# The norm of the next block moved from ahead of the recurrence's chunks to between them, and inverse images ahead of the x transfer

### What is the reference?

```python
h = modulate(rms_norm(x, norm1_g), shift1, scale1)          # over D_MODEL = 1024
proj = h @ w_in                                             # q, k, v, beta, decay, gates
qkv = silu(causal_conv(dn_qkv))                             # 4 taps
# per chunk and head: L is lower triangular, 128x128 here (64 in the reference)
T = triangular_solve(L + eye, eye)                          # inverse
u = T @ (v * beta);  w = T @ (kb * exp(gc))
def step(state, ...):                                       # one chunk after the other
    v_new = u_c - w_c @ state
    o_c = q_c @ state + a_c @ v_new
    state = state * d_c + k_c.T @ v_new
# then attention, out norm, branch products, x + gate1 * (merged @ w_out), and a SwiGLU of width 2816
```

### What was edited?

In `stage_a` of blocks 1 and 2 nothing of the next norm is left; its squares and adds come after the first chunk of `stages_c_b`, its sums and its spread in the second, its scaling after the third, after the fourth and behind the last key products. The norm of block 1, made at the end of block 0, stays where it was. `end_inverse` moves into the last unit of `stage_a`, ahead of `channel_out`, and the queue stores and loads the inverses before it loads x. `keys_state` and `residual` of the first chunk move ahead of the levels that merge the inverse.

```diff
@@ -512,17 +512,17 @@
                     load_unit(g)
                     if g - RING >= 2:
                         load_slab(g - RING)
-                    if u == KVT - 1 and b < NB - 1:
-
-                        sp.wait_ge(unit_done, KVT * (b + 1))
-                        sp.wait_ge(ba_prod, b + 1)
-                        load_x(b + 1, 0, 4)
-                        load_x(b + 1, 4, 8)
                 if 0 < b < NB - 1:
                     store_inverses(b - 1)
                     load_inverses(b - 1)
+                if b < NB - 1:
+
+                    sp.wait_ge(unit_done, KVT * (b + 1))
+                    sp.wait_ge(ba_prod, b + 1)
+                    load_x(b + 1, 0, 4)
+                    load_x(b + 1, 4, 8)
             for g in range(G_ATQ + RING, len(STREAM)):
-                if g == G_ATQ + RING + 2:
+                if g == G_ATQ + RING + 1:
                     store_inverses(NB - 2)
                     load_inverses(NB - 2)
                 if g == G_FILL + 5:
@@ -581,10 +581,12 @@
             for b in range(NB):
                 if b:
                     sweep_bases(pool, b - 1, 0, BASE - 1)
-                if b < NB - 1:
-                    norm_power(b + 1)
+                if b == 0:
+                    norm_power(1)
                 for t in range(NT):
                     key_root(NT * b + t)
+                    if t == 1 and 0 < b < NB - 1:
+                        norm_power(b + 1)
 
             def attention_power(t):
                 n = slice(HEADS if t == 0 else 0, HEADS + KV_HEADS)
@@ -767,6 +769,8 @@
 
                         act.wait_ge(kv_prod, NT * (b - 1))
                         act.wait_ge(f_ready, NT * b)
+                    if b and u == KVT - 1:
+                        end_inverse(b - 1)
                     channel_out(n, n, DN_HEADS + u, bank(n % 2), BLK)
                     if u == 0:
                         act.wait_ge(ba_prod, b + 1)
@@ -781,12 +785,8 @@
                         keep_rows(ADA_FIRST + 2 * b)
                 channel_tanh(KVT * b + KVT - 1, block_channel(KVT * b + KVT - 1), BLK)
                 keep_rows(ADA_FIRST + 2 * b + 1)
-                if b < NB - 1:
-                    norm_squares(b + 1, range(2))
-                if b:
-                    end_inverse(b - 1)
-                if b < NB - 1:
-                    norm_squares(b + 1, range(2, KD))
+                if b == 0:
+                    norm_squares(1)
 
             def keys_squares(b, t):
 
@@ -862,7 +862,6 @@
 
             def stages_c_b(b):
                 c = NT * b
-                norm_some(b + 2, 0)
                 keep_x(c)
                 keep_x2(c)
                 for t in range(NT):
@@ -875,9 +874,12 @@
                         keep_x2(c + t + 1)
                     keys_squares(b + 1, t)
                     keys_decayed(b + 1, t)
-                    if t < 2:
-                        norm_some(b + 2, t + 1)
+                    if t == 0 and b + 2 < NB:
+                        norm_squares(b + 2)
+                    if t >= 2:
+                        norm_some(b + 2, t - 2)
                 decay_ratios(b + 1, NT - 1)
+                norm_some(b + 2, 2)
 
             clear_images()
             stage_a(0)
@@ -1262,9 +1264,9 @@
                     if u == 5:
                         modulation(ADA_FIRST + 2 * b)
                 silu(KVT * b + KVT - 1, block_channel(KVT * b + KVT - 1), BLK)
-                if b < NB - 1:
-                    norm_adds(b + 1)
-                    norm_mean(b + 1)
+                if b == 0:
+                    norm_adds(1)
+                    norm_mean(1)
                 modulation(ADA_FIRST + 2 * b + 1)
 
             def keys_norms(b, t):
@@ -1339,11 +1341,12 @@
 
             def stages_c_b(b):
                 c = NT * b
-                norm_some(b + 2, 0)
+                residual(c)
                 merge_t(c)
                 merge_u(c)
                 for t in range(NT):
-                    residual(c + t)
+                    if t:
+                        residual(c + t)
                     if t:
                         key_products(b + 1, t - 1)
                     if t < NT - 1:
@@ -1352,9 +1355,14 @@
                     update_state(c + t)
                     if t < NT - 1:
                         merge_u(c + t + 1)
-                    if t < 2:
-                        norm_some(b + 2, t + 1)
+                    if t == 0 and b + 2 < NB:
+                        norm_adds(b + 2)
+                    if t == 1 and b + 2 < NB:
+                        norm_mean(b + 2)
+                    if t >= 2:
+                        norm_some(b + 2, t - 2)
                 key_products(b + 1, NT - 1)
+                norm_some(b + 2, 2)
 
             stage_a(0)
             stage_b_alone(0)
@@ -1699,9 +1707,9 @@
                     if u == 5:
                         ada_product(ADA_FIRST + 2 * b)
                         decay_sums(b)
-                if b < NB - 1:
-                    norm_stat(b + 1)
-                    norm_spread(b + 1)
+                if b == 0:
+                    norm_stat(1)
+                    norm_spread(1)
                 ada_product(ADA_FIRST + 2 * b + 1)
 
             def turn_features(b, t):
@@ -1807,13 +1815,14 @@
 
             def stages_c_b(b):
                 c = NT * b
+                keys_state(c)
                 level_x(c)
                 level_y(c)
                 level_x2(c)
                 level_u(c)
                 for t in range(NT):
-                    keys_state(c + t)
                     if t:
+                        keys_state(c + t)
                         key_grams(b + 1, t - 1)
                     if t < NT - 1:
                         level_x(c + t + 1)
@@ -1823,9 +1832,13 @@
                     turn_features(b + 1, t)
                     if t < NT - 1:
                         level_x2(c + t + 1)
+                    if t == 1 and b + 2 < NB:
+                        norm_stat(b + 2)
                     state_products(c + t)
                     if t < NT - 1:
                         level_u(c + t + 1)
+                    if t == 1 and b + 2 < NB:
+                        norm_spread(b + 2)
                 key_grams(b + 1, NT - 1)
 
             for k in range(ADA_FIRST):
```

### Where does the old version spend its time?

One profiled execution on the slowest core, in us unless ns is written; L12 is line 12 of the kernel. 1 busy time (PEld: TensorE's weight loads), 2 busy tenths in 40 slices (PEclk: granted clock), 3 DMA queues, 4 the chain that ended last, 5 costly groups with the idle time before them and its releaser, 6 DMA issues.

```text
span 1095.9 us, 15285 instructions; the slowest of 8 cores (1092.3 to 1095.9 us)
## 1 busy us (share of the span) xinstructions
PE 852.5 (78%) x5675; PEld 721.9 (66%) x5675; DVE 569.6 (52%) x1164; ACT 460.8 (42%) x1032; POOL 207.1 (19%) x255
## 2 busy tenths in 40 slices
PE   2349845977399973789779785667988889999997
PEld 1126634645377643677459675556988779999997
DVE  2065555376445665455853445881226665455554
ACT  2145346433456343454343254435333344444442
POOL 1000001284000770003830011523440000000000
PEclk9969875899569986579889687688898979999999
DMA  9613340233400435003335100224234435555553
GB/s 267 217 39 116 116 153 0 81 113 131 119 1 11 130 111 156 37 1 97 116 92 158 58 1 20 60 66 107 78 97 130 137 101 187 178 191 177 189 177 115
DMA packets 57515, 118.61 MB, mean 108 GB/s; under 512 B 30432, under 2 KB 31584, under 8 KB 55392
## 3 DMA queue, kind: packets, MB, share of 16 engines
q1 hardware_dynamic: 56864, 117.59, 35.1%
q10 hardware_dynamic: 576, 0.04, 0.0%
HBM read 113.42 MB, written 4.19 MB: 107 GB/s over the span
## 4 chain that ended last, share of the span: by engine, by line
PE 59%; DVE 16%; issue 9%; ACT 8%; DMA 4%; DVEq 3%; POOL 1%; SPq 1%; ACTq 0%; POOLq 0%
PE ps L1640 29%; PE ps L1741 6%; PE ps L2041 6%; DMA w_raw<-in_wstream 3%; PE ps L1600 2%; DVE acc L1193 2%; PE ps L1612 2%; DVE inv_c L435 2%; ACT t_sq L798 1%; PE ps L1658 1%; DVE tmp_c L432 1%; PE ps L1733 1%; PE ps L1859 1%; DVE h_lo L1108 1%; DVE xs L1101 1%
## 5 line engine op out<-in xcount | busy, mean ns | idle before, releaser
L1640 PE MATMUL ps<-h_hi,w_hi 128*128 128x256 f32 (+2 forms) x800 | 270.0, 337 | 15.9 <-DVE w_lo L1068 14.2
L1640 PE MATMUL ps<-h_lo,w_hi 128*128 128x256 f32 (+2 forms) x800 | 262.3, 328 | 0.0
L1640 PE MATMUL ps<-h_hi,w_lo 128*128 128x256 f32 (+2 forms) x800 | 261.5, 327 | 0.0
L1068 DVE TENSOR_TENSOR w_lo<-w_raw,w_hi 128x1024 fp32r<-128x1024 f32 x124 | 156.5, 1264 | 97.2 <-ACT w_hi L644 96.7
L644 ACT ACTIVATE w_hi<-w_raw 128x1024 fp32r<-128x1024 f32 x144 | 151.8, 1055 | 108.6 <-PE ps L1640 47.1
L1640 PEld LDWEIGHTS ps<-h_hi,w_hi 128*128 128x128 f32 x800 | 160.5, 201 | 53.1 <-issue 27.1
L1640 PEld LDWEIGHTS ps<-h_hi,w_lo 128*128 128x128 f32 x800 | 160.0, 200 | 11.1
L1640 PEld LDWEIGHTS ps<-h_lo,w_hi 128*128 128x128 f32 x800 | 160.8, 201 | 9.7
L1193 DVE SCALAR_TENSOR_TENSOR acc<-cin,taps,acc 128x512 f32<-128x512 f32 (+1 forms) x108 | 85.5, 792 | 8.4 <-ACT acc L707 2.5
L702 ACT ACTIVATE cin<-ps 128x512 f32<-128x512 f32 x32 | 19.1, 598 | 145.2 <-PE ps L1640 106.8
L432 POOL TENSOR_TENSOR tmp_c<-nt_c,inv_c 64x31 f32<-64x31 f32 (+15 forms) x93 | 60.0, 645 | 46.8 <-DMA nt_c<-scratch_nt 33.3
(11 more groups left out here) (303 smaller groups left out, 1572.5 us busy)
## 6 DMA issues: line engine op xcount, KB each, us to landing
w_raw<-in_wstream SPq DMA_DIRECT2D x144, 512.0 KB, 4.1
ada_slab<-in_ada_w SPq DMA_DIRECT2D x32, 512.0 KB, 4.3
xs<-in_x SPq DMA_DIRECT2D x8, 1024.0 KB, 7.9
ada_buf<-in_ada_w SPq DMA_DIRECT2D x8, 1024.0 KB, 22.6
scratch_nt<-ck_nt SPq DMA_DIRECT2D x16, 64.0 KB, 1.9
nt_c<-scratch_nt SPq DMA_DIRECT2D x4, 256.0 KB, 3.6
scratch_t<-inv_c SPq DMA_DIRECT2D x4, 256.0 KB, 6.4
scratch_u<-nt_c SPq DMA_DIRECT2D x4, 256.0 KB, 2.9
```

The lines of the kernel that those rows point to most:

```text
L1068: dve.tensor_tensor(w_lo[g % RING][:, :], w_raw[g % RING][:, :], w_hi[g % RING][:, :].bitcast(fp32), ALU.subtract).then_inc(w_low, 1)
L1640: last = pe.matmul(dst, w, (lo if part == 1 else hi)(k), start=(first and k == kk[0] and part == 0), stop=(final and k == kk[-1] and part ...
```

### How fast was the old version?

| | before |
|---|---|
| time, median of 3 runs | 1102.22 us (1099.46 to 1104.06) |
| profiled execution: its time, its span on the slowest core | 1097.62 us, 1095.9 us |
| busy: TensorE, VectorE, ScalarE, GpSimd | 78%, 52%, 42%, 19% |
| spans of the 8 cores | 1092.3 to 1095.9 us |
| share of the chain that ended last: PE, DVE, issue, ACT, DMA | 59%, 16%, 9%, 8%, 4% |

### Faster or slower?

The kernel now needs 0.56% more time.

| | before | after |
|---|---|---|
| time, median of 10 runs | 1100.02 us | 1106.09 us |
| ratio of the undisturbed runs, 95% interval | | 1.0056 (1.0039 to 1.0072) |
| spans of the 8 cores in the profiled execution | 1092.3 to 1095.9 us | 1095.4 to 1103.1 us |
| busy: TensorE, VectorE, ScalarE, GpSimd | 78%, 52%, 42%, 19% | 78%, 52%, 42%, 19% |

The kernel became 0.56% slower, where 1.0% faster was forecast. (Medians also hold runs in which the chip was disturbed; the ratios leave those out.)

What follows compares the result with a forecast made beforehand. TensorE was taken as bound by a chain of other engines in two middle seams; per seam -18 + 5 + 5 + 3 = -5 us, with slightly less image waiting about -11 us in all: 1091 us, range 1078 to 1104.

Steps and rivals of the forecast that it cites:

- 13 us were forecast: Work coming back inside the chunks and next projection's head, per seam: 5 us squares and adds, 5 sums and spread, 3 scaling.
- The earlier start: At each middle seam's head, the first solve, at 304.41 us before, was to come 18 us earlier.
- Squares and adds: Ahead of the second chunk's residual and new values: eight at about 0.78 us a tile, 5 of 6.3 us on the path.
- Sums, power and spread: These parts of the next block's norm, now in the second chunk, were to cost 5 us per seam.
- Scaling: Four x tiles fewer in front, four in the third chunk, two just ahead of the next projection: 3 us per seam.
- The way to the other side: New waits inside chunks may keep TensorE's clock low, 12.62 us of work becoming about 18.7; near 1112 us; slower 0.14.

### Why was the prediction wrong?

Three words first. A seam runs from the end of a block's last projection unit to the end of the next block's first; the change acts in two of them. A solve is the product of a chunk's residual (ck_vr) with its inverse image (img_u), four in a seam, and the stretches between solves show what each chunk took. h_lo is the low part of a scaled x tile, which the next projection reads. All stretches are medians over the eight cores, first and second seam.

The main cause of the slower time: the change did start the recurrence 18.7 and 19.1 us earlier in the two seams it touches, but the chunks and the head of the next projection, which now hold the norm, became 21.5 and 21.0 us longer, where 13 us were forecast. So each seam is 2.8 and 2.1 us longer (90.5 and 92.3 us before, 93.3 and 94.4 us after). Half of what came back stands where the x tiles are now scaled, behind the third chunk and behind the last one: +3.6 and +2.0 us from the third to the fourth solve, +7.1 and +8.4 us from the fourth solve to the end of the next projection's first unit. With the scaling of the last four tiles cut to a column and nothing else changed, the kernel was faster than before (ratio 0.9924, 0.9858 to 0.9990).

- **The earlier start: the size was right.** The forecast was that the first solve comes 18 us earlier, because the images no longer queue behind x and the squares, and ScalarE no longer scales ahead of lc_x. The first solves of the slowest cores of the two kernels lie 17.8 us apart. What now ends TensorE's idle time is the modulation (6.1 us for ada_sum), and in the first seam of the slowest core the chunk's products on the images did not wait for a transfer. The images ahead of x gain nothing by themselves: with the norm put back in front and the images left ahead of x, the first solve came 39.4 and 39.0 us after the last unit (37.2 and 37.6 us before the change) and the kernel's ratio was 1.0017 (0.9990 to 1.0043). The norm moved with the images left behind x was not tried.
- **Squares and adds: 5 us forecast, 3.6 and 3.7 us measured.** With six of the eight tiles cut short the stretch from the first to the second solve fell from 18.7 to 15.6 us, so it is these that cost it.
- **Sums, power and spread: 5 us forecast, 7.2 and 6.9 us measured.** The work named is there, and the clock adds to it. Before, this stretch (second to third solve) took 12.1 us at a granted clock of 1.00; after, 19.1 us at 0.53 on the same core, with TensorE busy 17.44 us instead of 8.37 us, of which 3.9 us are sums and spread. In the stretch ahead of it TensorE had waited 3.5 us behind the adds. Seven useless products in that wait gave back 2.0 us of this stretch in the medians, about 4 us in the three of sixteen cases in which its clock came to 0.75, and 5.0 us of both seams together; the ratio was 0.9987 (0.9953 to 1.0020) in place of 1.0056 (1.0039 to 1.0072).
- **Scaling: 3 us forecast, 10.7 and 10.4 us measured. This is the step that failed.** The forecast booked four tiles in a row in the third chunk and two just ahead of the projection, together at 3 us. Two more tiles, scaled behind the fourth chunk, are in none of its terms, and no reading of the trace stood behind the 3 us. Four tiles in a row stand ahead of the fourth chunk's residual, where TensorE now waits 5.7 us for ck_vr; on the four cores that had the same clock there before, 0.91, the stretch grew by 5.0 us. Another four stand between the last state update and the projection, with the last decay ratios and key products in between, so that TensorE waits 3.7 us for h_lo on core 3 and is busy 17.69 us instead of 14.60 us, at a clock of 0.83 instead of 0.94. With these last four tiles cut to a column the last stretch fell by 4.1 and 4.8 us. With only the last two moved ahead of the key products, and no work left out, it fell by 2.8 and 3.8 us, the clock from the first product of the projection on was 1.00 instead of 0.88 on core 3, and the ratio was 0.9972 (0.9923 to 1.0022). The part ahead of the fourth residual was not tried by itself; it is read from the wait.
- **The way to the other side** named in the forecast, that new waits inside the chunks keep TensorE at the low clock, did occur, from the second to the third solve and at the head of the projection; from the third to the fourth solve the clock was higher than before on core 3 (0.91 against 0.54). The forecast had priced this way near 1112 us and given slower only 0.14; the time was 1106.1 us. TensorE executes its products in program order (so the Trainium skill, "TensorE: Matmul & The Clock Gate", section "Step-by-step: what each phase is for"). The trace of core 3 agrees: in the 5.7 us for ck_vr and the 2.9 us for the last h_lo no later product ran.
- **What stays open.** The seams explain 4.9 us. The medians differ by 6.1 us, and the interval of the ratio is 4.3 to 7.9 us, so no remainder is shown. If there is one, two things in the profiled execution bear on it: one core waited 3.1 us for img_u in the second seam (a seam of 97.9 us), and four cores needed 59.2 to 59.4 us for block 2's projections instead of 57.9 to 58.2, while the other four needed 57.5 or 57.6; why these and not others was not tried. How much of the growth is the norm's own work and how much the lower clock is settled only as far as the runs above go.

### What carries over to other kernels?

When work is taken out of a long idle time of the bottleneck engine and strewn over a serial chain that follows, list every piece of it, and book it in full at each place where an in-order engine must finish it before the chain's next step. Look above all at the last piece: here two tiles of scaling behind the final key products decided between slower (ratio 1.0056) and level (0.9972, 0.9923 to 1.0022, with these tiles ahead of the key products). Put the piece that the next stage waits for ahead of work that it does not wait for. Many short waits can cost more than one long one: here the granted clock rose one stretch later (0.53 instead of 1.00 from the second to the third solve), so count the work behind such waits at the lower level too.

### What did the runs show of the hardware that was not expected?

- In the kernel before, on core 3, TensorE was busy 14.69 of 15.10 us with the chunk's small products and the granted clock over this stretch was still 0.51; it was 1.00 in the next. In the changed kernel, where it was busy 14.82 of 18.70 us, the next stretch too had 0.53. A high busy share with small products did not bring the clock up at once.
- Useless products can pay: 7 products of 128x512 in the 3.5 us wait of the second chunk gave a ratio of 0.9987 (0.9953 to 1.0020) in place of 1.0056 (1.0039 to 1.0072), while 13 of them at the head of the seam's first wait of 6.1 us, 3.26 us of work, changed nothing that can be measured (1.0034, 0.9995 to 1.0072).
- The same products in the same place did not have the same effect on every core: in 13 of 16 cases the clock of the next stretch was 0.60 and it took 17.1 or 17.2 us, in three it was 0.75 and took 15.3 to 15.4 us.
